# A hybrid decoder step on one core: stage lengths and TensorE's V rows for part 3

## The chip, the cores and the metric

The kernel runs on one core of a Trainium2 chip. The metric is device time in microseconds, the median of several runs. All arithmetic is in fp32.

## The reference, cut to what matters

```
n  = rmsnorm(x);  proj = n @ w_in                     # 1024 prompt tokens, 8 sample tokens, D = 1024
u  = sigmoid(gA) * window_attention(...) + sigmoid(gB) * gated_linear_attention(...)
h  = x + u @ w_out
xk = rmsnorm(h);  q = xk @ peer_wq                    # 8 heads, two halves each
s  = q . subkeys;  16 best of each half, 16 best sums -> eidx, g = softmax(best sums)
# per token 8 * 16 = 128 experts:
act = gelu(peer_u[eidx] . xk)                         # 128 "U rows" of 1024 per token
y   = h + sum_e (g * act)[e] * peer_v[eidx[e]]        # 128 "V rows" of 1024 per token
out = rmsnorm(y)
```

For the 8 sample tokens the attention reads a cache of 128 positions, and the linear attention reads and writes one state (4 x 128 x 256) per token.

## The kernel before

The 1024 prompt tokens are cut into four parts (`c` = 0 to 3) of two tiles of 128 tokens. Part 3 (`c == SC == 2`) also carries the 8 sample tokens. Each part goes through the same stages: norm, projections (`fm`, `va`), attention (`at`), `gate`, linear attention (`gla`, and `sgla` for the sample), `rb`, `gb`, merge (`mg`), output projection (`wo`), second norm (`n2`), queries and scores (`q`, `sr`), and the choice of experts (`rt`).

The expert rows of the part before are worked on beside these stages, in steps of two items; an item is one gathered U row and one gathered V row for each of 128 tokens. The U row's dot product is VectorE's (line 1585). The V row is either added by VectorE (line 1631) or by two TensorE matmuls with a diagonal matrix of weights, which ScalarE makes (lines 968 and 1305). Every engine's program holds the same steps at the same stages: `marks(c)` spreads a part's 128 steps over its stages in proportion to the lengths in `stages(c)`, and `BY_PE` says how many of a step's two V rows TensorE takes in each stage. Gathers go through a ring of 20 places (up to 6 more where other tiles are not in use), which `MARKS` also times.

Of the kernel before, what the change touches and what calls it, by code (L numbers as in the profile page):

```python
# [14 lines left out]
SC = 2  # L15
# [162 lines left out]
def gla_units(c):  # L178

    return [(h, t, n) for h in range(HB) for t, n, R in pair_jobs(c) if R == P]  # L180


def ga_after(c, n):

    h, t, k = gla_units(c)[n]
    return h if t + k == CH[c] else None
# [18 lines left out]
    return ("between", 0) == mixer_order(c)[-1]  # L205


def stages(c):

    s = c == SC  # L210
    tokens = lambda w: w + 6 * s
    out = [(("norm", i), 12) for i in range(2)]
    out += [(("fm", b), 13 if c == SC + 1 else 10) for b in range(FMB)] + [(("va", 0), tokens(10))]
    out += [(("at", n, i), (tokens(10) if i == 0 and n % CH[c] == 0 else 10) + 3 * s) for n in range(4 * CH[c] + 2) for i in range(2)]
    out += [(("gate", i), 13) for i in range(3)]
    out += [(("gla", n, i), tokens(10) if i == 4 and ga_after(c, n) is not None else 10) for n in range(len(gla_units(c))) for i in range(6)]
    out += [(("sgla", b), 14) for b in range(NS + 1)] if s else []
    out += [(("rb", u), tokens(13)) for u in range(4)] + [(("gb", u), tokens(13)) for u in range(4)] + [(("mg", 0), 10)]
    out += [(("wo", u), tokens(13)) for u in range(4)] + [(("n2", i), 10) for i in range(2)]
    out += [(("q", q), 12) for q in range(HC + 1)] + ([(("sr", g), 18) for g in range(4)] if s else [])  # L220
    out += [(("rt", i), 9) for i in range(12)]
    return out


def marks(c):

    if c == 0:
        return {k: 0 for k, _ in stages(c)}
    lo = 0 if c == 1 else SEG_STEP[SEG_OF[FIRST[c - 1]]] - MARGIN
    hi = SEG_STEP[SEG_OF[FIRST[c]]] - MARGIN  # L230
    total, done, out = sum(w for _, w in stages(c)), 0, {}
    for k, w in stages(c):
        out[k] = lo + (hi - lo) * done // total
        done += w
    return out
# [71 lines left out]
def last_before(e, step):  # L307
# [5 lines left out]

BY_PE = {"norm": 2.0, "fm": 0.8, "va": 0.8, "at": 1.0, "gate": 2.0, "gla": 1.45, "sgla": 1.3, "rb": 0.0, "gb": 0.0, "mg": 0.0,
         "wo": 0.0, "n2": 0.5, "q": 1.2, "sr": 2.0, "rt": 2.0}


def rows_by_pe():

    rate = [1.0] * QUADS  # L320
    for c in range(1, NCH):
        last = None
        for (key, _) in stages(c):
            if last:
                for q in range(MARKS[c][last], MARKS[c][key]):
                    rate[q] = BY_PE[last[0]]
            last = key

    for q in SEG_DONE[:WHOLE - 1]:
        for b in range(q - 1, q + 2):  # L330
            rate[b] = 0.0
    rows, debt = [], 0.0
    for r in rate:
        debt += r
        rows.append(max(0, min(2, int(debt + 0.5))))
        debt -= rows[-1]
    return rows


PE_ROWS = rows_by_pe()  # L340


# [1896 lines left out]
```

## Time and profile before

| | before |
|---|---|
| median of 3 runs | 3673.85 us (3651.34 to 3678.75) |
| the profiled execution's own time, its span | 3656.36 us, 3654.6 us |
| TensorE matmul, weight load | 2815.2 us (77%), 1789.7 us (49%) |
| VectorE | 2732.1 us (75%) |
| ScalarE | 735.0 us (20%) |
| GpSimd, which issues the gathers | 2054.0 us (56%) |
| mean granted TensorE clock | 0.869 |
| DMA | 1297.18 MB, mean 355 GB/s over the span |

Shares are of the whole span, and the stages differ, so the stretches below say more. In them a DMA share of 1.02 at about 420 GB/s is the highest that occurs.

### The profile page before, as it was taken

The numbers are of one execution on the slowest core, as the hardware profiler recorded it, in microseconds if no ns is written. First come the engines' busy times: TensorE is split into PE (matmuls) and PEld (weight loads), VectorE is DVE, ScalarE is ACT, GpSimd is POOL, SyncE is SP. The second block draws the span as 40 slices with busy tenths as digits, with TensorE's granted clock in tenths as the row PEclk, the third lists the DMA queues.
The fourth block names the chain that finished last, engine by engine and source line by source line (L and its number), as shares of the span: only waits on it lengthen the run. The fifth ranks groups of instructions, "written<-read, shape, count | busy, mean of one in ns | idle before, by whom it ended". The sixth has DMA issues, their size and how long they took to land.

```text
span 3654.6 us, 33395 instructions
## 1 busy us (share of the span) xinstructions
PE 2815.2 (77%) x9988; PEld 1789.7 (49%) x9988; DVE 2732.1 (75%) x5949; ACT 735.0 (20%) x1779; POOL 2054.0 (56%) x1820
## 2 busy tenths in 40 slices
PE   8888579788795998788998677868878745655655
PEld 7777566456662765453665254635665311111111
DVE  1631697987798957876888898788778867777777
ACT  1421023332111122223211112322211111011011
POOL 0000247776666656655666677777776656555553
PEclk9989799999898989889999788989988868777777
DMA  4124679999999989889999999989999998999998
GB/s 161 47 87 170 227 312 420 381 372 406 420 420 408 383 325 400 317 309 369 420 410 393 336 404 414 402 341 379 395 420 420 335 387 331 427 427 427 427 427 342
DMA packets 305140, 1297.18 MB, mean 355 GB/s; under 512 B 35401, under 2 KB 44641, under 8 KB 252065
## 3 DMA queue, kind: packets, MB, share of 16 engines
q0 software_dynamic: 260352, 1082.25, 74.3%
q1 hardware_dynamic: 44608, 212.81, 15.0%
q8 instruction: 81, 1.33, 0.1%
q14 instruction: 99, 0.80, 0.1%
HBM read 1279.33 MB, written 17.66 MB: 355 GB/s over the span
## 4 chain that ended last, share of the span: by engine, by line
PE 31%; DVE 27%; DMA 17%; issue 12%; another core or an unknown queue 4%; DVEq 3%; POOL 3%; ACT 2%; ACTq 0%; PEldq 0%; SPq 0%; PEld 0%; POOLq 0%
PE vsum L968 9%; PE bank L1058 8%; DVE ringb L1585 8%; DMA ringb<-in_uv,eidx 8%; DVE acc L1631 5%; PE bank L1100 4%; DMA wring<-in_uv,eidx 3%; PE bank L1258 2%; DVE scT L2030 1%; PE n2p L1058 1%; DMA arena<-in_uv,eidx 1%; DMA qkb<-in_uv,eidx 1%; POOL ringb L785 1%; PE bank L1116 1%
## 5 line engine op out<-in xcount | busy, mean ns | idle before, releaser
L968 PE MATMUL vsum<-ringb,diag 128*128 128x512 f32 x1700 | 937.7, 693 | 327.4 <-ACT diag L1305 233.5
L785 POOL DMA_INDIRECT ringb<-in_u,eidx x655 | 705.4, 1077 | 784.6 <-DVE eidx L1712 402.6
L785 POOL DMA_INDIRECT ringb<-in_v,eidx x656 | 714.7, 1089 | 336.5 <-issue 176.5
L1585 DVE SCALAR_TENSOR_TENSOR ringb<-ringb,n2p 128x1024 f32<-128x1024 f32 x655 | 773.7, 1216 | 64.5 <-DMA vgb<-in_xp 18.5
L968 PEld LDWEIGHTS vsum<-ringb,diag 128*128 128x128 f32 x1700 | 349.3, 218 | 802.3 <-issue 421.1
L1058 PE MATMUL bank<-wring,nTb 128*128 128x256 f32 (+1 forms) x2768 | 630.7, 388 | 31.7 <-DMA wring<-in_w 24.0
L1058 PEld LDWEIGHTS bank<-wring,nTb 128*128 128x128 f32 (+1 forms) x2768 | 499.1, 182 | 166.2 <-issue 34.0
L1631 DVE SCALAR_TENSOR_TENSOR acc<-ringb,wgt,acc 128x1024 f32<-128x1024 f32 x316 | 405.1, 1282 | 5.0 <-DMA ringb<-in_v,eidx 1.4
L1305 ACT ACTIVATE diag<-cst,wgt 128x128 f32<-128x128 f32 x535 | 202.3, 396 | 870.1 <-DVE wgt L1601 623.8
L768 POOL DMA_INDIRECT ringb<-in_uv,eidx x170 | 249.8, 1469 | 188.3 <-DVE vgb L1631 89.4
L1585 DVE SCALAR_TENSOR_TENSOR ringb<-ringb,oab 128x1024 f32<-128x1024 f32 x170 | 207.8, 1224 | 105.8 <-DMA ringb<-in_uv,eidx 105.8
L1100 PE MATMUL bank<-nTb,wring 128*128 128x256 f32 (+1 forms) x1056 | 238.0, 382 | 10.5 <-issue 5.3
L1100 PEld LDWEIGHTS bank<-nTb,wring 128*128 128x128 f32 x1056 | 200.8, 190 | 56.8 <-issue 22.7
L1258 PE MATMUL bank<-nTb,wring 128*128 128x256 f32 (+1 forms) x944 | 225.5, 393 | 3.6 <-issue 2.2
L1258 PEld LDWEIGHTS bank<-nTb,wring 128*128 128x128 f32 x944 | 185.4, 198 | 54.2 <-issue 26.6
L1070 PE MATMUL bank<-cst,oab 128*128 128x128 f32 (+1 forms) x208 | 43.5, 392 | 119.9 <-DVE oab L1853 36.9
L1327 ACT ACTIVATE arena<-bank 128x512 f32<-128x512 f32 (+1 forms) x118 | 55.6, 489 | 335.8 <-PE bank L1258 148.3
L1631 DVE SCALAR_TENSOR_TENSOR vgb<-ringb,wgt,vgb 128x1024 f32<-128x1024 f32 x85 | 108.6, 1277 | 0.0
L1070 PEld LDWEIGHTS bank<-cst,oab 128*128 128x128 f32 (+1 forms) x208 | 38.9, 218 | 127.1 <-issue 44.7
L1909 DVE CUSTOM_DVE_ANT_0 Pbb<-bank,cst,sink 128x256 f32<-128x256 f32 (+1 forms) x116 | 48.9, 470 | 66.0 <-PE bank L1116 41.2
L785 POOL DMA_INDIRECT n2t<-in_u,eidx x51 | 56.7, 1111 | 67.4 <-ACT n2p L1290 34.5
L1348 ACT ACTIVATE Pbb<-bank 128x512 f32<-128x512 f32 (+1 forms) x56 | 30.7, 549 | 263.2 <-PE bank L1058 204.0
(415 smaller groups left out, 3661.8 us busy)
## 6 DMA issues: line engine op xcount, KB each, us to landing
wring<-in_w SPq DMA_DIRECT2D x152, 1024.0 KB
ringb<-in_v,eidx POOLq DMA_INDIRECT x656
ringb<-in_u,eidx POOLq DMA_INDIRECT x655
n2t<-scratch_n SPq DMA_DIRECT2D x14, 512.0 KB
bTb<-in_keysT SPq DMA_DIRECT2D x4, 1024.0 KB
vgb<-in_xp SPq DMA_DIRECT2D x4, 1024.0 KB, 8.8
arena<-in_s SPq DMA_DIRECT2D x8, 512.0 KB
out_ss<-arena SPq DMA_DIRECT2D x8, 512.0 KB
```

Of the source, the lines that this page charges most:

```text
L768: pool.indirect_dma_start(out=piece[s], out_offset=None, in_=a["uv"], in_offset=place).then_inc(piece_here[s], 16)
L785: pool.indirect_dma_start(out=ring[r], out_offset=None, in_=a["u"] if kind == "u" else a["v"], in_offset=place)\
L968: last = mm(out[:, g * 512:(g + 1) * 512], lhs, row[:, g * 512:(g + 1) * 512], start=(x == first), stop=(x == end))
L1058: last = mm(ps[0:R, i * UC:(i + 1) * UC], nT[:, k, lo:lo + R], w[:, k, :], start=(k == 0), stop=(k == KC - 1))
L1070: last = tr(ps[:, i * R:(i + 1) * R], oa[0:R, t, k * P:(k + 1) * P], ident[0:R, 0:R])
L1100: last = mm(ps[0:M, 0:wide], lhs, nT[:, k, 0:wide], start=(k == 0), stop=(k == KC - 1))
L1258: last = mm(ps[:, 0:wide], w[:, k, (q % 2) * P:(q % 2 + 1) * P], nT[:, k, 0:wide], start=(k == 0), stop=(k == KC - 1))
L1305: A(diag[:, n % DIAGS, :], ident, ACT.Copy, scale=wgt[:, m % 2, at:at + 1]).then_inc(diag_ready, 1)
L1327: A(dst, src, ACT.Copy, scale=scale).then_inc(evac["act"].sem, evac["act"].did(key))
L1585: STT(row, row, 1.0, n2, ALU.mult, ALU.mult, accum_out=dg[:, m % 2, at:at + 1]).then_inc(used(("u", x))[0], 1)
L1631: STT(y, row, wgt[:, m % 2, at:at + 1], y, ALU.mult, ALU.add).then_inc(used(("v", x))[0], 1)
L1909: last = v.tensor_tensor_reduce(Pb[:, n % 2, h, lo:2 * P], ps[:, i * 256 + lo:(i + 1) * 256], dist[:, lo:2 * P], SL[4 * q + h], sink[:, 4 ...
```

## The change

For part 3 alone, `stages` returns lengths from a new table `LONG`, shared evenly among the pieces of a stage, and `rows_by_pe` takes TensorE's rows per step from a second table, `WITH_SAMPLE`. The other parts keep both. `LONG` adds up to 1280 for 128 steps, so its tenths are steps.

```diff
+LONG = {"norm": 11, "fm": 120, "va": 20, "at": 167, "gate": 37, "gla": 309, "sgla": 39, "rb": 76, "gb": 81, "mg": 13, "wo": 74, "n2": 10,
+        "q": 166, "sr": 92, "rt": 65}
+
+def by_length(out):
+    count = {}
+    for k, _ in out:
+        count[k[0]] = count.get(k[0], 0) + 1
+    return [(k, 60 * LONG[k[0]] // count[k[0]]) for k, _ in out]
 
 def stages(c):
...
-    return out
+    return by_length(out) if s else out
 
 BY_PE = {"norm": 2.0, "fm": 0.8, "va": 0.8, "at": 1.0, "gate": 2.0, "gla": 1.45, "sgla": 1.3, "rb": 0.0, "gb": 0.0, "mg": 0.0,
          "wo": 0.0, "n2": 0.5, "q": 1.2, "sr": 2.0, "rt": 2.0}
+WITH_SAMPLE = {"norm": 2.0, "fm": 0.0, "va": 0.0, "at": 0.0, "gate": 1.97, "gla": 1.28, "sgla": 0.71, "rb": 0.0, "gb": 0.0, "mg": 1.2,
+               "wo": 0.0, "n2": 1.93, "q": 0.73, "sr": 2.0, "rt": 2.0}
 
-                    rate[q] = BY_PE[last[0]]
+                    rate[q] = (WITH_SAMPLE if c == SC else BY_PE)[last[0]]
```

Steps of part 3 by stage, worked out from the lengths:

| stage | norm | fm+va | at | gate | gla | sgla | rb+gb | mg+wo+n2 | q | sr | rt |
|---|---|---|---|---|---|---|---|---|---|---|---|
| before | 1.9 | 16.6 | 23.3 | 3.1 | 21.2 | 10.1 | 12.2 | 8.5 | 16.4 | 5.8 | 8.7 |
| after | 1.1 | 14.0 | 16.7 | 3.7 | 30.9 | 3.9 | 15.7 | 9.7 | 16.6 | 9.2 | 6.5 |

## Rows read from the trace of the kernel before

**Rows 1.** The page, its costliest groups: the dots and the two ways of V rows.

```profile
L968 PE MATMUL vsum<-ringb,diag 128*128 128x512 f32 x1700 | 937.7, 693 | 327.4 <-ACT diag L1305 233.5
...
L1585 DVE SCALAR_TENSOR_TENSOR ringb<-ringb,n2p 128x1024 f32<-128x1024 f32 x655 | 773.7, 1216 | 64.5 <-DMA vgb<-in_xp 18.5
...
L1631 DVE SCALAR_TENSOR_TENSOR acc<-ringb,wgt,acc 128x1024 f32<-128x1024 f32 x316 | 405.1, 1282 | 5.0 <-DMA ringb<-in_v,eidx 1.4
```

**Rows 2.** Windows of 60 us: each engine's busy time, clock, DMA share, GB/s.

```profile
core 0: us, PE busy (x) PEld busy (x) DVE busy (x) ACT busy (x) POOL busy (x), PEclk, DMA share, GB/s
...
1500.00:1560.00 60.00, 51.73 (x178) 30.62 (x178) 52.47 (x92) 16.18 (x29) 36.50 (x33) 0.88 0.83 293
1560.00:1620.00 60.00, 54.39 (x218) 33.58 (x217) 46.48 (x70) 16.08 (x26) 33.60 (x32) 0.91 0.86 308
...
1740.00:1800.00 60.00, 60.00 (x272) 40.66 (x271) 58.42 (x86) 9.97 (x18) 42.75 (x38) 1.00 1.02 420
...
1980.00:2040.00 60.00, 37.79 (x91) 16.82 (x92) 55.72 (x246) 7.80 (x22) 32.97 (x35) 0.80 0.89 318
```

**Rows 3.** The chain of waits, 1380 to 2330 us: start, length, what.

```profile
1661.73 13.11 DMA out_ss<-arena
1674.86 9.89 DMA arena<-in_s
```

## The prediction

> Part 3 lies at about 1210 to 2090 us of the trace, an estimate from where its sample and routing work stands. In most of that stretch the gathers bind: DMA sits at its highest share, 1.02 and 420 GB/s [rows 2]. A step gathers four rows of 128 tokens, about 2.1 MB with nothing else, so some 5 us at that rate and near 6 with the weights. Where the share is lower, the kernel loses time to its engines: in the linear attention (0.83 and 0.86, with both TensorE and VectorE 46 to 54 us busy of 60) and in the routing (0.89, VectorE 55.7 of 60) [rows 2]. Those shortfalls over part 3 add up to some 45 to 60 us, the most there is to win.
>
> The change gives linear attention 31 steps instead of 21, attention 17 instead of 23, the sample's state updates 4 instead of 10, routing 6.5 instead of 9. Ten more steps beside the linear attention move some 60 us of gathers to where DMA has room; against that its engines get 10 x 2 dots and about 10 more V rows on VectorE, 24 + 13 us at 1216 and 1282 ns [rows 1], which lengthen the stage by perhaps 25 us. TensorE gives up about 40 V rows in the part, 1.39 us each, to VectorE at 1.28, some 51 us; VectorE, near 0.8 busy, has room for them in the projections and attention [rows 1, 2]. The sample's updates hang on a chain of stores and loads of 13 and 10 us that doesn't shrink with its steps [rows 3], so part of the gain is lost there: DMA falls idle beside only four steps. I count 60 less 25 for linear attention, 5 for routing, and 15 lost in the sample's stage: some 25 us less.
>
> The strongest way to the other side: the sample's chain stays 80 us long with 4 steps' gathers beside it, leaving DMA half idle, while linear attention becomes bound by VectorE; the kernel then takes 3700 us.
>
> I predict 3650 us, between 3610 and 3690; faster by over 1% 0.27, within 1% 0.62, slower by over 1% 0.11.

## The result, and the profile after

The changed kernel is slower, by half a per cent.

| | before | after |
|---|---|---|
| median of 27 runs each, side by side | 3657.18 us (3633.8 to 3678.75) | 3677.0 us (3662.49 to 3691.95) |
| ratio, after to before | | 1.0054, 95% interval 1.0039 to 1.0069 |
| span of the profiled execution | 3654.6 us | 3682.6 us |
| mean granted TensorE clock | 0.869 | 0.854 |
| V rows of part 3 that TensorE takes (of 256 in 128 steps) | 136 | 99 |

The page after, its costliest groups, has the lines that answer to [rows 1]:

```profile
L982 PE MATMUL vsum<-ringb,diag 128*128 128x512 f32 x1580 | 862.5, 689 | 319.7 <-ACT diag L1319 248.3
...
L1599 DVE SCALAR_TENSOR_TENSOR ringb<-ringb,n2p 128x1024 f32<-128x1024 f32 x654 | 772.3, 1216 | 64.5 <-issue 19.9
...
L1645 DVE SCALAR_TENSOR_TENSOR acc<-ringb,wgt,acc 128x1024 f32<-128x1024 f32 x346 | 443.6, 1282 | 6.8 <-DMA ringb<-in_v,eidx 3.0
```

One operation takes what it took before (689 for 693 ns, 1216, 1282). The change only moved rows: TensorE has 120 matmul records fewer in its group and VectorE 30 additions more. So a V row is four matmul records on TensorE, not two; the whole trace of before has 2172 of them for 543 rows.

For the stages, the trace was cut at the moments when VectorE begins the first dot product of a stage's first step. The next windows are of the kernel before. They are linear attention, the sample's states, queries, and routing. Columns are as in [rows 2]. A DMA share of about 1.02 is again what a stretch with full DMA shows; shorter ones reach 1.03 to 1.05, so it is not quite the highest that occurs.

```profile
1495.00:1658.00 163.00, 143.80 (x515) 86.42 (x515) 125.51 (x204) 41.59 (x74) 97.30 (x88) 0.89 0.87 311
1658.00:1736.00 78.00, 67.11 (x193) 27.86 (x194) 55.02 (x96) 25.04 (x68) 41.27 (x40) 0.91 0.98 371
...
1877.00:1998.00 121.00, 110.18 (x437) 76.64 (x436) 101.33 (x368) 14.82 (x58) 70.61 (x69) 0.93 1.01 406
...
2035.00:2085.00 50.00, 28.87 (x54) 12.28 (x55) 41.68 (x110) 12.70 (x28) 33.88 (x34) 0.74 0.92 344
```

The same four stages after the change:

```profile
1468.00:1669.00 201.00, 162.52 (x557) 93.86 (x557) 159.53 (x255) 46.93 (x86) 143.59 (x125) 0.86 0.96 360
1669.00:1718.00 49.00, 42.25 (x123) 17.10 (x122) 36.43 (x63) 17.67 (x52) 16.81 (x15) 0.85 0.88 293
...
1881.00:2017.00 136.00, 106.56 (x426) 75.02 (x425) 115.37 (x381) 16.36 (x59) 77.83 (x72) 0.86 0.98 382
...
2062.00:2109.00 47.00, 20.90 (x50) 9.07 (x49) 37.23 (x101) 11.42 (x23) 26.85 (x26) 0.75 0.84 301
```

DMA moves more in linear attention (360 GB/s for 311), as meant. It moves less in the three others. VectorE is busy 34.0 us more in linear attention, which is 38 us longer for 9 steps more.

This cut has a flaw at one place. The sample's stage has nine pieces, and with only four steps beside them its first step stands behind its second state update. So in every kernel with four steps there, the last 8 to 9 us of the window of linear attention already belong to the sample's stage; with ten steps it is 1.8 us. Cut instead at VectorE's first state update, linear attention and the sample's stage are, before and then after:

```profile
1495.20:1656.60 161.40, 142.40 (x512) 86.02 (x513) 123.94 (x200) 40.83 (x72) 96.17 (x87) 0.89 0.87 311
1656.60:1735.60 79.00, 68.11 (x195) 27.90 (x194) 56.02 (x98) 25.40 (x69) 42.21 (x41) 0.91 0.98 371
```

```profile
1467.50:1659.80 192.30, 157.04 (x546) 92.12 (x546) 155.44 (x246) 44.83 (x81) 143.15 (x124) 0.87 0.96 358
1659.80:1718.00 58.20, 48.07 (x133) 19.18 (x134) 41.02 (x73) 19.77 (x57) 17.75 (x16) 0.80 0.90 312
```

So linear attention grew by 31 us and the sample's stage shrank by 21 us.

The steps of part 3 and the time they took, cut at the first dots as at first, for every kernel that was profiled (steps, us):

```
                        norm-at     gate, gla   sgla       rb-wo       n2       q           sr, rt     part 3
before                  41  283.8   25  182.9   10  77.2   19  127.8   2 14.1   16  120.3   15  87.3   893.3
before, second trace    41  283.7   25  181.4   10  73.6   19  130.9   2 14.1   16  114.9   15  88.1   886.6
after                   31  241.1   35  227.7    4  49.0   24  153.6   1  9.3   17  135.9   16  92.7   909.3
lengths_only            31  247.2   35  224.0    4  50.9   24  155.1   1  9.3   17  127.6   16  94.9   909.0
shares_only             41  285.6   25  179.2   10  75.2   19  132.1   2 11.6   16  127.2   15  87.8   898.8
front_shares_back       31  248.0   35  223.2    4  50.8   24  154.0   1  9.3   17  135.2   16  94.7   915.0
sample_steps_back       31  240.6   29  194.9   10  78.2   24  150.3   1  9.3   17  138.2   16  95.1   906.5
queries_share_back      31  240.9   35  222.0    4  49.9   24  153.3   1  9.3   17  128.9   16  92.5   896.6
early_steps_alone       31  249.5   35  228.2   10  78.5   19  129.4   2 22.1   16  110.8   15  88.9   907.5
late_steps_alone        42  292.7   24  193.7    4  45.9   24  154.8   1  9.3   17  125.4   16  94.1   915.9
```

Part 3 grew by 16 us between the first two profiles of before and after, 19 us against the mean of both traces of before (890.0). The medians differ by 20 us, so as far as single traces can say, nearly the whole loss lies in part 3.

### The profile page after: what moved, and what is told of

Its sections match the earlier page's. It is cut to its first block, busy times and chain, and to the rows that moved or that the text cites. A ratio compares the mean times of both kernels' runs of the same rounds, so it can differ in the third digit from the quotient of the medians.

```text
span 3682.6 us, 33069 instructions
## 1 busy us (share of the span) xinstructions
PE 2765.6 (75%) x9840; PEld 1772.7 (48%) x9840; DVE 2777.6 (75%) x5986; ACT 727.0 (20%) x1744; POOL 2068.5 (56%) x1820
## 4 chain that ended last, share of the span: by engine, by line
DVE 31%; PE 29%; DMA 17%; issue 11%; DVEq 4%; another core or an unknown queue 3%; POOL 3%; ACT 2%; PEldq 0%; ACTq 0%; PEld 0%; SPq 0%; POOLq 0%
DVE ringb L1599 10%; PE bank L1072 8%; DMA ringb<-in_uv,eidx 7%; PE vsum L982 7%; DVE acc L1645 7%; PE bank L1114 4%; DMA wring<-in_uv,eidx 3%; PE bank L1272 2%; PE n2p L1072 2%; DMA arena<-in_uv,eidx 1%; DVE scT L2044 1%; DMA qkb<-in_uv,eidx 1%; DMA wring<-in_w 1%; POOL ringb L799 1%
## 5 line engine op out<-in xcount | busy, mean ns | idle before, releaser
L799 POOL DMA_INDIRECT ringb<-in_u,eidx x654 | 717.3, 1097 | 799.6 <-DVE eidx L1726 403.6
L982 PE MATMUL vsum<-ringb,diag 128*128 128x512 f32 x1580 | 862.5, 689 | 319.7 <-ACT diag L1319 248.3
L799 POOL DMA_INDIRECT ringb<-in_v,eidx x656 | 727.1, 1108 | 321.8 <-issue 177.2
L1599 DVE SCALAR_TENSOR_TENSOR ringb<-ringb,n2p 128x1024 f32<-128x1024 f32 x654 | 772.3, 1216 | 64.5 <-issue 19.9
L982 PEld LDWEIGHTS vsum<-ringb,diag 128*128 128x128 f32 x1580 | 323.4, 216 | 772.1 <-issue 391.8
L1645 DVE SCALAR_TENSOR_TENSOR acc<-ringb,wgt,acc 128x1024 f32<-128x1024 f32 x346 | 443.6, 1282 | 6.8 <-DMA ringb<-in_v,eidx 3.0
L1319 ACT ACTIVATE diag<-cst,wgt 128x128 f32<-128x128 f32 x498 | 188.1, 396 | 871.3 <-DVE wgt L1615 617.4
```

Source lines behind the costliest of these rows:

```text
L799: pool.indirect_dma_start(out=ring[r], out_offset=None, in_=a["u"] if kind == "u" else a["v"], in_offset=place)\
L982: last = mm(out[:, g * 512:(g + 1) * 512], lhs, row[:, g * 512:(g + 1) * 512], start=(x == first), stop=(x == end))
L1319: A(diag[:, n % DIAGS, :], ident, ACT.Copy, scale=wgt[:, m % 2, at:at + 1]).then_inc(diag_ready, 1)
L1599: STT(row, row, 1.0, n2, ALU.mult, ALU.mult, accum_out=dg[:, m % 2, at:at + 1]).then_inc(used(("u", x))[0], 1)
L1645: STT(y, row, wgt[:, m % 2, at:at + 1], y, ALU.mult, ALU.add).then_inc(used(("v", x))[0], 1)
```

## The experiments

Theory A: the shares cost, since VectorE paces some stages. Theory B: the lengths cost, since steps left stages where DMA then idles. Each ratio is to the kernel before as it ran beside that kernel. The first four kernels ran beside each other on a chip whose kernel before took 3679.47 us.

**lengths_only**: the new lengths, the old shares.

```diff
-                    rate[q] = (WITH_SAMPLE if c == SC else BY_PE)[last[0]]
+                    rate[q] = BY_PE[last[0]]
```

> The new stage lengths of part 3 with TensorE's old shares of V rows everywhere (136 V rows of part 3 on TensorE; 99 in the changed kernel, 136 before). Theory A, the shares cost: VectorE, which got some 37 V rows more, paces the projections and the queries, and TensorE's clock sinks in the attention (0.85 to 0.70 in the windows). Then the lengths alone win what the linear attention won: about 3640 to 3650 us where the kernel before takes 3657, a ratio of 0.995 to 0.998, the attention's clock back at 0.8 or more and the queries' stage back near 120 us. Theory B, the lengths cost: fewer steps beside the attention and the sample's states leave DMA idle there. Then this kernel is as slow as the changed one or slower, 1.004 to 1.008.

Measured: 3696.52 us, ratio 1.0053 (1.0035 to 1.0072). The lengths alone cost what the whole change costs. Theory A's forecast of a gain falls; theory B's holds. The queries' stage did come back to 127.6 us.

**shares_only**: the old lengths, the new shares.

```diff
-    return by_length(out) if s else out
+    return out
```

> The old stage lengths of part 3 with the new shares (89 V rows of part 3 on TensorE, none in projections and attention). Theory A: slower than the changed kernel or like it, a ratio to the kernel before of 1.005 to 1.012, with attention at a clock near 0.7 and longer than 166 us for its 23 steps, and 16 steps of projections longer than 89 us. Theory B: the shares do no harm, 0.995 to 1.001.

Measured: 3698.86 us, ratio 1.0052 (1.0026 to 1.0079), TensorE's clock 0.64 in attention. So the shares cost too; theory B's "no harm" falls. Attention's 23 steps took 174.9 us for 166.4 and the 16 steps of `fm` 99.3 us for 88.5, both longer, as theory A had it. Yet the step of `va` between them took 9.0 us for 26.5, so norm to attention as a whole took 285.6 us, only 2 us more than before. The queries' stage took 127.2 us for 120.3 and 114.9. Part 3 of this one trace is only 9 us over the mean of before, less than the median says; part 4, whose program is the same but for where its V rows fall, was 849.4 us for 831.2 in it.

**front_shares_back**: the changed kernel with the old shares in projections and attention.

```diff
-WITH_SAMPLE = {"norm": 2.0, "fm": 0.0, "va": 0.0, "at": 0.0, "gate": 1.97, "gla": 1.28, "sgla": 0.71, "rb": 0.0, "gb": 0.0, "mg": 1.2,
+WITH_SAMPLE = {"norm": 2.0, "fm": 0.8, "va": 0.8, "at": 1.0, "gate": 1.97, "gla": 1.28, "sgla": 0.71, "rb": 0.0, "gb": 0.0, "mg": 1.2,
```

> The changed kernel with the old shares in projections and attention alone (0.8, 0.8, 1.0; 123 V rows on TensorE). Theory A, if its main part lies there: the ratio to the kernel before falls from 1.0054 to 0.999 to 1.002, projections take some 5 us less and attention 10 to 15 us less, its clock 0.8 or more. If the queries' share (0.73 for 1.2) or theory B carries the loss: 1.004 to 1.006, with the stages' times as in the changed kernel.

Measured: 3707.0 us, ratio 1.0073 (1.0043 to 1.0102): not a recovery, if anything worse. These are the changed kernel's attention and then this one's, 16 steps in each:

```profile
1303.00:1441.00 138.00, 113.38 (x547) 90.95 (x548) 104.59 (x218) 39.22 (x105) 72.73 (x65) 0.70 0.86 322
```

```profile
1336.00:1472.00 136.00, 123.96 (x628) 87.06 (x628) 88.35 (x203) 47.28 (x128) 72.19 (x66) 0.90 0.85 317
```

The clock rose from 0.70 to 0.90, TensorE took 13 V rows more, VectorE had 16 us less to do, and the stage lasted as long, 138 and 136 us. So neither the clock nor VectorE's load of V rows set its length here.

**sample_steps_back**: the changed kernel with 10 steps beside the sample's states, taken from linear attention.

```diff
-"gla": 309, "sgla": 39
+"gla": 249, "sgla": 99
```

> The changed kernel with 10 steps beside the sample's state updates instead of 4, taken from linear attention (25 for 31), new shares kept. Theory B in the form that the prediction gave (the chain of state stores and loads leaves DMA idle beside four steps): the ratio falls from 1.0054 to 1.002 or less. Theory A: the sample's stage grows again from 49 to about 77 us, linear attention shrinks by about 25 us, and the ratio stays at 1.004 to 1.008.

Measured: 3693.59 us, ratio 1.0047 (1.0026 to 1.0069). The sample's stage grew by 29.2 us, gate and linear attention shrank by 32.8. The starved chain of state loads, as the prediction priced it, is not the cause.

Left open was which move of the lengths carries the loss, and whether the queries' share carries that of the shares. The next four ran beside each other, where the kernel before took 3659.75 us.

**queries_share_back**: the changed kernel, one number.

```diff
-"q": 0.73
+"q": 1.2
```

> The changed kernel with TensorE's old share in the queries' stage alone (1.2 V rows a step for 0.73: 20 of its 34 V rows for 12). Theory Q, this share gives part 3 about half of what it lost: the queries' stage falls from 136 to about 128 us, part 3 from 909 to about 901 us, and the ratio to the kernel before from 1.0054 to about 1.003. Rival, VectorE has room there and the 8 us between the kernels so far are chance or come from where the stage begins: 134 us or more, and 1.004 to 1.007.

Measured: 3667.79 us, ratio 1.0025 (1.0005 to 1.0044). The window of the stage:

```profile
1866.00:1995.00 129.00, 114.16 (x460) 79.82 (x459) 105.33 (x373) 18.59 (x66) 76.51 (x72) 0.93 1.00 401
```

VectorE is busy 10.0 us less than in the changed kernel's 136 us, DMA moves 401 GB/s for 382, and the stage is 7 us shorter. GpSimd's waits (us in total, times, longest) in the changed kernel's window and then in this one's:

```profile
POOL ringb L799 <- DVE ringb L1599: 21.8, 21, 2.8
POOL n2t L799 <- DVE n2t L1599: 17.2, 1, 17.2
```

```profile
POOL ringb L799 <- DVE ringb L1599: 17.6, 20, 4.0
...
POOL ringb L799 <- PE vsum L982: 9.5, 1, 9.5
POOL n2t L799 <- DVE n2t L1599: 6.2, 1, 6.2
```

Gathers stood 39.0 us for places that VectorE held, and 23.8 us with the old share, besides 9.5 us for one that TensorE held. That the dots come later when VectorE also adds more V rows is the reading that fits; no run separates it. The stage's time bears theory Q out: all three traces with the new lengths and 0.73 have 135.2 to 138.2 us here, all three with 1.2 have 125.4 to 128.9. The ratio came out as theory Q had it too, but its interval and that of the changed kernel (1.0039 to 1.0069) just overlap.

**early_steps_alone**: the old shares and `LONG` with the new values only up to linear attention (307), the old steps behind.

```diff
+LONG = {"norm": 11, "fm": 120, "va": 20, "at": 167, "gate": 37, "gla": 307, "sgla": 101, "rb": 61, "gb": 61, "mg": 8, "wo": 61, "n2": 16,
+        "q": 164, "sr": 58, "rt": 88}
```

> Old shares everywhere, and of the new lengths only the move of 10 steps from projections and attention to gate and linear attention (30 steps for 40, and 35 for 25). Theory E, a step costs about as much in one stage as in the other, since its VectorE work stands in series with linear attention's own: projections and attention fall by 36 us or so (281 to 245), gate and linear attention rise by about 41 (183 to 224), part 3 is 0 to 8 us longer, ratio 0.999 to 1.003. Rival, the one of the prediction (linear attention has room, the loss comes from the later moves): linear attention rises by less than 30 us, ratio under 0.998.

Measured: 3658.28 us, ratio 0.9990 (0.9965 to 1.0015). Moving ten steps into linear attention changes nothing that could be measured. Its one profiled execution spans 3671.6 us, above the median, and holds a part 3 of 907.5 us, so its stages can't be priced to a few us; but norm to attention fell by 34 us and gate and linear attention rose by 46 against the mean of before, which shows no sign of room in linear attention, though 15.1 us of the growth are a single wait of VectorE for ScalarE that no other trace has:

```profile
1472.00:1675.00 203.00, 170.57 (x570) 97.07 (x570) 151.37 (x245) 45.77 (x88) 137.01 (x127) 0.90 0.92 346
```

**late_steps_alone**: the old shares and the old steps up to linear attention (one step apart, by rounding), the new ones behind.

```diff
+LONG = {"norm": 19, "fm": 155, "va": 13, "at": 234, "gate": 31, "gla": 212, "sgla": 39, "rb": 76, "gb": 81, "mg": 13, "wo": 74, "n2": 10,
+        "q": 166, "sr": 92, "rt": 65}
```

> Old shares, and of the new lengths only what takes 6 steps from beside the sample's states (10 to 4) and gives them to the stages behind (rb to rt, 52 for 58). Theory E: the sample's stage falls by only 26 us, the stages behind rise by about 37 (280 to 317), part 3 is 8 to 13 us longer, ratio 1.002 to 1.004. Rival, the early move carries the whole loss of the new lengths: part 3 within 3 us, ratio 0.999 to 1.001.

Measured: 3684.92 us, ratio 1.0059 (1.0032 to 1.0085). This is the move that costs. By the table the sample's stage gave back 29.5 us against the mean of before and the stages behind it took 34.9 us more, only 5 us of the 25 that the median moved by (22 by the ratio). Cut at the first state update, the sample's stage gave back only 22.9 us (77.2, the mean of both traces of before, to 54.3), which makes it 12 us. Attention and linear attention were longer too in this trace, though only one step changed place there, and this execution was itself some 11 us above its median. So the timing shows which move costs; the trace shows about half of it in the stages. Its sample's stage and routing:

```profile
1695.00:1741.00 46.00, 41.85 (x127) 17.78 (x127) 32.89 (x60) 15.75 (x49) 15.84 (x15) 0.93 0.90 296
...
2077.00:2125.00 48.00, 21.28 (x51) 9.33 (x50) 37.43 (x102) 11.12 (x23) 26.75 (x27) 0.78 0.81 292
```

**before_again**: the kernel before, for a second trace.

> The kernel before, unchanged, for a second trace of it from the same chip as the others. Every theory expects a ratio of 1.000, and part 3 at 893 us within 3 us if the stages' times of one trace can be compared at all; parts 2 and 4, the same program in every kernel here, have spread by 30 and 19 us from trace to trace, and this trace shows whether they lie apart for the kernel before too.

Measured: 3666.53 us, ratio 1.0015 (0.9989 to 1.0040). Part 3 was 886.6 us, 7 us under the first trace, a spread twice what was expected. Part 2, the same program, was 734 us for 722, and part 4 840 for 831. Single stages agree within 1 to 6 us. Differences under that are not used.

## Why the prediction was wrong

**The outcome.** 3650 us was forecast against a before of 3674, a gain of some 25 us. The kernel became 20 us slower (3657.18 to 3677.0 us, ratio 1.0054), a loss where a gain was forecast, though the time itself lies between the 3610 and 3690 that were given. The 25 us of gain are 60 less 25, plus 5 for routing, less 15; with the 5 taken off, as the sentence can also be read, they would be 15. The hoped-for 35 us of the first two terms did not arrive, and the last term, a loss, did. Two things carry the loss, the first shown by timing, the second by the time of its stage and, at the edge of the intervals, by timing:

- The move of six steps from beside the sample's state updates to the stages behind them (10 to 4 there; 52 to 58 from `rb` to `rt`). With this move alone and all shares old the kernel took 1.0059 (1.0032 to 1.0085) of the kernel before. With only the other move, ten steps from projections and attention into linear attention, it took 0.9990 (0.9965 to 1.0015).
- TensorE's share of V rows in the queries' stage. With that one number put back from 0.73 to 1.2 the changed kernel took 1.0025 (1.0005 to 1.0044) instead of 1.0054 (1.0039 to 1.0069), and the stage 129 us for 136.

**"60 less 25 for linear attention": the step that failed.** The prediction took the ten steps away in front at 6 us each, from DMA at its full rate, and let linear attention grow by 25 us under them. Measured between the profiled executions of the two kernels: norm to attention, which gave up ten steps, shrank by 43 us, and gate and linear attention grew by 45. Of the 45, 7 us are the sample's own first work; up to VectorE's first state update it was 38 us, and in the other kernels with the same steps 32 to 35 in three and 46 in one. So the move won nothing that could be timed. The two errors were these:

- Linear attention had little room. DMA's share was low there (0.87), but because the steps waited their turn. VectorE runs the steps and the stage's own work in one program order; up to the first state update nine more steps made it busy 31 us more, 124 to 155, and the stage 31 us longer, 161 to 192. The prediction had some 37 us of VectorE work for ten steps, and then discounted it to 25 because VectorE showed idle time. Most of the idle time stayed: 37.5 and 35.3 us in the two traces of before, 30.4 to 36.9 in the three kernels with nine steps more and the new share of V rows, 39.8 and 51.6 in the two with nine steps more and the old share. In the changed kernel 9.4 us of it are a wait for the load of the sample's first state, for 2.5 before. A few steps did find room: with only three more than before (25, the other six put back beside the sample's states) the stage took 166.1 us for 161.5 and 159.3, with 13 us more VectorE work; six further ones cost 20 to 26 us.
- The steps taken away in front were not at DMA's price either. Attention's seven steps gave 29 us, 4.1 us a step, and DMA was not at its full rate there: its share was 0.90 before and 0.86 after. In the projections (`fm` and `va`) three steps less gave 7 us with TensorE's V rows as before, and `fm` kept TensorE busy nearly all of the time. The windows of `fm` and of attention, before and then `fm` after:

```profile
1194.00:1283.00 89.00, 89.00 (x353) 65.30 (x352) 80.56 (x172) 15.13 (x53) 64.56 (x57) 1.00 1.00 399
...
1309.00:1476.00 167.00, 141.28 (x642) 96.81 (x641) 113.21 (x236) 50.67 (x138) 101.23 (x94) 0.85 0.90 354
```

```profile
1202.00:1284.00 82.00, 78.68 (x345) 62.36 (x344) 77.63 (x160) 14.39 (x46) 51.50 (x45) 1.00 0.97 377
```

That a step costs its VectorE time in linear attention is read from the traces, and VectorE's load alone does not set the stage: with 5 V rows more on TensorE there, and so 5.7 us less for VectorE, the same steps took 189.5 us for 188.4. The chain of work that ended last has V rows on TensorE, dots and additions in 39% of the stage before and in 40% after: the steps stand between the stage's own operations on both engines. No wait of any engine there, before or after, is put down to a gathered row, though one of 9.0 us after has no cause that the profile names. GpSimd needs some 1.45 us for each gather there with the pause behind it (124 gathers in 192 us, so it stood still for little); that it would be the next limit is an estimate that no run tests.

The waits of GpSimd, which issues the gathers, show what linear attention's low DMA share was. Before the change, in its window:

```profile
POOL ringb L785 <- PE vsum L968: 27.7, 10, 6.2
POOL ringb L785 <- issue: 20.1, 66, 0.3
POOL n2t L785 <- PE vsum L968: 8.6, 1, 8.6
```

After the change:

```profile
POOL ringb L799 <- issue: 33.3, 107, 1.0
POOL ringb L799 <- PE vsum L982: 9.5, 4, 3.4
POOL n2t L799 <- issue: 2.8, 8, 0.7
POOL n2t L799 <- PE vsum L982: 2.5, 1, 2.5
```

The three numbers are us in total, times, longest. Before, gathers stood 36 us for a ring place that TensorE had not yet released; after, 12 us. More steps in the stage removed most of that wait and filled DMA (0.96), and the stage grew all the same. A busier DMA was a sign of more work in the window, not of a shorter kernel.

By a sentence in the Trainium skill, Perfetto Trace Analysis, section Optimization Strategy, kernels with several regimes "may be improved by interleaving those regimes in addition to optimizing within each regime". It says may; here the regimes were already interleaved, and moving ten steps more toward the one with the lower DMA share gave 0.9990 (0.9965 to 1.0015), no gain that could be measured.

**"5 for routing": wrong.** Two steps less were to let DMA fill. The stage fell only from 50 to 47 us and its DMA share fell too, 0.92 to 0.84. VectorE's own work there, the choice of experts, stayed: 41.7 us busy before, 37.2 after. Removing steps saved 1.4 us each.

**"15 lost in the sample's stage": about right in size, the mechanism only in part.** The chain of state stores and loads was said not to shrink with the steps. The stage did shrink, but by less than six steps at 6 us: from its first state update it took 79.0 and 75.4 us before and 54 to 60 us with four steps, 3 to 4 us a step, and DMA's share fell from 0.98 to 0.90. The pieces of the chain did not all stay as they were, nor did all of them shrink. Before the change they were, beside the two of 13.11 and 9.89 us:

```profile
1691.06 5.66 DMA out_ss<-arena
1697.15 8.69 DMA out_ss<-arena
1705.86 8.54 DMA arena<-in_s
```

In the changed kernel the chain has these, the first a load of one of the first states, issued as linear attention ends:

```profile
1647.14 16.91 DMA arena<-in_s
...
1683.14 5.46 DMA out_ss<-arena
1688.62 7.54 DMA arena<-in_s
```

With the six steps put back beside the chain at the cost of linear attention the ratio was still 1.0047 (1.0026 to 1.0069), so few steps there are not by themselves the loss. What costs is where the six steps went: the stages behind took 35 to 38 us more for them with the old share in the queries (384 to 387 us for 349), about 6 us each. Most of this is the full DMA price of `rb` to `wo`, 5 us a step (five steps, 25 us), and the queries, 8 to 11 us for one step. Less the 18 to 23 us that the sample's stage gave back from its first state update on, these sums leave a loss of 12 to 20 us in the three kernels with the late move and the old share in the queries; the timed ratio of the late move says about 22 us. Two traces of the same kernel differ by 7 us in part 3, so the rest can't be told.

**"VectorE has room": right in one place, wrong in another.** In projections and attention, taken together, it had: with TensorE's old shares back there the changed kernel took 1.0073 (1.0043 to 1.0102), not less than 1.0054. In the queries it had not: VectorE's busy time rose to 115.4 us of 136, DMA fell to 382 GB/s, and with the old share the stage took 129 us. Before the change it was busy 101 of 121 us there already, and stood 14 us for scores; the prediction looked only at projections and attention. It didn't price the eight V rows moved there (10 us of VectorE). It also took a V row on TensorE as two operations, 1.39 us; it is four, by the group of before 937.7 / 1700 x 4 = 2.2 us. That error changed no step of the sum, since TensorE's relief was not credited with time. In part 3 TensorE's busy time fell by 50 us for 37 rows (775 to 725), less than 37 times 2.2, with its granted clock lower in several stages.

**The strongest way to the other side** named linear attention bound by VectorE, which came true in part (its idle time stayed, its load alone did not set the length), and a sample's chain of 80 us, which did not (58 us from the first state update). Its 3700 us overstated the loss.

**Left open.** The lengths alone cost 1.0053 and the shares alone 1.0052, yet both together 1.0054, and with the new lengths and all old shares the queries took only 127.6 us and the kernel still 1.0053. So the prices of single moves can't be added. The traces offer a part: with the new lengths the new shares shorten norm to attention by some 6 us (247.2 and 248.0 us with old shares, 241.1, 240.6 and 240.9 with new), with the old lengths they don't (283.8 and 283.7 with old, 285.6 with new). The rest is within the intervals.

## What to carry to other kernels

Price moved background work by what its removal shortens and its arrival lengthens, stage by stage, from busy time in program order; here both were 3 to 6 us a step almost everywhere, so rearranging could win little and lost where a stage already had DMA full or VectorE near full. Cut the stages where their own work begins, and not where the moved work does: else the cut moves with the change, here by 7 us. An idle share of an engine in a stage is room only if something can be slid into the gaps; where the program order puts the new work between the waits, the stage can grow by nearly all of it, as this one did. Sum every stage that receives work, not only the ones meant to gain, and take a second trace of the unchanged kernel before reading differences of a few us.

## What the runs showed of the hardware

- TensorE's granted clock was lower in attention and the stage was not longer. Without V rows on TensorE in attention the mean granted clock was 0.70 of full speed over 138 us, with 13 of them 0.90 over 136 us. Ahead of it in both, projections ran at 1.00 with the engine busy nearly all the time. The Trainium skill, TensorE: Matmul & The Clock Gate, section What's actually happening, has two levels, 1.2 and 2.4 GHz, chosen by how busy the engine was; the means lie between them and the less busy stage has the lower one, so the trace agrees.
- All gathers and weights together came at up to 420 GB/s over whole windows of 60 us, with the core's DMA share at 1.02. The Trainium skill, DMA: Bandwidth & Descriptors, section Where 436 GB/s comes from, gives 435 GB/s for the ports into the core's memory, and says that for transfers between HBM and that memory the HBM side, about 358 GB/s, binds; it gets the 358 by dividing the stack's rate between two cores. The trace doesn't agree with that for one core running by itself: 420 GB/s was measured, and of the whole kernel's 1297 MB 1279 were read from HBM.
- The same program's part of 120 steps took 720 to 753 us in ten executions on different occasions, the spread of more than 4% being in single stages (attention 118 to 132 us, linear attention 145 to 159). The medians of whole runs of the unchanged kernel lay within 0.6% of each other (3657.18, 3659.75 and 3679.47 us).
